# A reordered prelude, a main stage of 64 slots instead of 72, and eight modulation pieces moved into the feed-forward stage

## The edit

- Prelude. VectorE alone builds the B and C stacks (both halves); GpSimd keeps the weight loads and the small copies out of the tables. Only table 0 precedes the norms of quarters 0 and 1; the sums of squares of x 0 to 7 still come during the B loop. Tables 4 to 11 are interleaved on ScalarE with the evictions of quarters 0 and 1. DIAG has eight buffers. The xpos stores come after all B stores. Turns 2 and 3 are cut in halves with strips between them, and the C stacks and strips 4 to 7 fall into the main stage's slots 0 to 3 (before: 5 to 7 in slots 0 to 2).
- Main stage. 64 slots. Slots 8 to 31 run 32 scan steps (four in three slots), slots 32 to 63 one each. Three of four slots hold a `w_ada` piece: 48 pieces in the stage.
- Feed-forward. The last 2,048 columns of `w_ada` (the gate) come as 8 pieces of 1 MB (by the layout of `w_ff1`), multiplied ahead of groups G = 3 to 10 of the first unit; the gate's row form is made at G = 12.
- `PACKET` is 4096 instead of 8192. It alters only the loads of `w_in_v` and `w_glu`, whose rows are 8,192 elements long.

```diff
@@ -205,16 +207,30 @@
 
 
     LAG = 8
-    SLOTS = 64 + LAG
+    SLOTS = 64
+
+    def steps(t):
+
+        if t < LAG:
+            return []
+        return list(range((t - LAG) * 4 // 3, (t - LAG + 1) * 4 // 3)) if t < 32 else [t]
+
+    UB_AT = (0, 6, 12, 18, 24, 32, 40, 48)
 
     def ub_of(t):
 
-        gt, i = divmod(t - LAG + 8, 8)
-        return (gt, i) if 0 <= gt < 8 and i < 4 else None
-
-
-
-    PACKET = 8192
...
+
+
+
+    PACKET = 4096
+
+    def mod_of(t):
+
+        return 3 * (t // 4) + t % 4
 
     def flat(tile):
...
             wanted.append((("u", (t - 32) // 4), t, t + 3))
-        if t < 64:
-            wanted.append((("ada", 32 + t), t, t))
+        if t % 4 < 3:
+            wanted.append((("ada", 32 + mod_of(t)), t, t))
     free_at = [-2, -2, -2, -2, 16]
     held_by = [28, 29, 30, 31, None]
     for (kind, n), need, last in wanted:
...
 
+    GATE_AT, ROWS_AT = 3, 12
     ff1_pieces(0)
     for G in range(NG):
+        if 0 <= G + 1 - GATE_AT < 8:
+            fsrc.append((("gate", G + 1 - GATE_AT, 0), w_gate[G + 1 - GATE_AT]))
         if G + 1 < NG:
             ff1_pieces(G + 1)
...
             e.wait_ge(ac.sem, ac["bt", gt, 1])
             C("st_bt%d" % (gt % 2), 16).inc(
                 e.dma_start(out=rec1_d[4 * gt:4 * gt + 4, :, 0:256].rearrange("g p w -> p g w"),
                             in_=BTS[gt % 2].bitcast(F32).rearrange("p (g w) -> p g w", g=4)), gt)
         xp = C("st_xpos", 16)
-        e.wait_ge(xp.sem, xp[7])
-        for c in range(16):
+        for gt in range(8):
+            e.wait_ge(dv.sem, dv["pos", gt])
+            xp.inc(e.dma_start(out=xpos_d[gt * 128:(gt + 1) * 128, :], in_=XS[gt]), gt)
+
+        def tables(c):
             e.wait_ge(ac.sem, ac["cos", c])
             C("st_tab%d" % (c % 4), 16).inc(e.dma_start(out=rec1_d[2 * c:2 * c + 2, :, 256:772].rearrange("g p w -> p g w"),
                                                         in_=TAB[c % 4].rearrange("p (a g) w n -> p a (g w n)", a=2)), c)
+
+        for c in range(8):
+            tables(c)
+        e.wait_ge(xp.sem, xp[7])
         e.wait_ge(pe_.sem, pe_["T", 0])
         for i in range(8, 12):
             xload(e, i)
+        for c in range(8, 12):
+            tables(c)
+        e.wait_ge(pe_.sem, pe_["T", 1])
+        for i in range(12, 16):
+            xload(e, i)
+        for c in range(12, 16):
+            tables(c)
         for gt in range(8):
             e.wait_ge(dv.sem, dv["cs", gt])
-            e.wait_ge(po.sem, po["cs", gt])
             e.wait_ge(ac.sem, ac["cs", gt])
             C("st_cs%d" % (gt % 2), 16).inc(e.dma_start(out=rec2_d[4 * gt:4 * gt + 4].rearrange("g p x -> p g x"),
                                                         in_=CSB[gt % 2].rearrange("p g d w m -> p g (d w m)")), gt)
-            if gt == 0:
-                e.wait_ge(pe_.sem, pe_["T", 1])
-                for i in range(12, 16):
-                    xload(e, i)
             if gt >= 1:
                 strip_store(e, gt - 1)
         strip_store(e, 7)
...
@@ -446,31 +473,8 @@
         return mm
 
     def pool_start(e):
-        done, dv, ac, ld = C("s_pool"), C("s_dve"), C("s_act"), C("ld_c", 16)
-
-        def tt(out, a, b, op, name=None):
-            done.inc(e.tensor_tensor(out=out, in0=a, in1=b, op=op), name)
-            e.wait_ge(done.sem, done.n)
...
+        done, ac, pe_ = C("s_pool"), C("s_act"), C("s_pe")
+        for i in range(32):
             piece(e, i)
         for c in range(16):
...
-            if gt == 4:
-                pe_ = C("s_pe")
-                e.wait_ge(pe_.sem, pe_["T", 2])
-                C("ld_wv0", 16).inc(e.dma_start(out=flat(WV[0]), in_=w_in_v[0], max_dma_last_dim=PACKET), "wv")
-            if gt >= 5:
-                pool_pieces(e, gt - 4, gt - 3)
...
 
-        mods(0, 3)
+        mods(0, 6)
+        rows(0)
+        mods(6, 7)
         for gt in range(8):
-            rows(gt)
-            mods(3 + 3 * gt, 6 + 3 * gt)
             flip_b(gt)
-        mods(27, 32)
-        turn(0)
-        turn(1)
+            mods(7 + 3 * gt, 8 + 3 * gt)
+            if gt < 7:
+                rows(gt + 1)
+            mods(8 + 3 * gt, 10 + 3 * gt)
+        mods(31, 32)
+        turn(0, 0, 16)
+        turn(1, 0, 16)
         strips(0)
+        turn(2, 0, 8)
         strips(1)
-        turn(2)
+        turn(2, 8, 16)
         strips(2)
+        turn(3, 0, 8)
         strips(3)
-        turn(3)
-        strips(4)
+        turn(3, 8, 16)
         return strips
 
     def act_start(e):
...
                                   bias=HPI), ("cos", c))
+
         start_root(e, 0)
-        turned(e, 0, range(16))
-        act_cs(e, 0)
         start_root(e, 1)
+        for c in range(4):
+            table(c)
+        e.wait_ge(dv.sem, dv["scm"])
+        for n in range(4):
+            turned(e, 0, range(4 * n, 4 * n + 4))
+            table(4 + n)
         for n in range(4):
             turned(e, 1, range(4 * n, 4 * n + 4))
-            if n:
-                squares(e, 7 + n)
-        squares(e, 11)
-        act_cs(e, 1)
+            table(8 + n)
+        for n in range(4):
+            table(12 + n)
+            squares(e, 8 + n)
+        act_cs(e, 0)
         start_root(e, 2)
-        act_cs(e, 2)
         for n in range(4):
             turned(e, 2, range(4 * n, 4 * n + 4))
             squares(e, 12 + n)
+            if n == 1:
+                act_cs(e, 1)
+        act_cs(e, 2)
+        start_root(e, 3)
+        turned(e, 3, range(8))
         act_cs(e, 3)
-        start_root(e, 3)
-        turned(e, 3, range(16))
-        act_cs(e, 4)
+        turned(e, 3, range(8, 16))
 
     def act_cs(e, gt):
         done, dv = C("s_act"), C("s_dve")
...
-                t1, t2 = (x[:, 0:512].rearrange("p (g n h) -> p g n h", g=4, n=8) for x in TV)
-                done.inc(e.tensor_tensor(out=t1, in0=pr, in1=br, op=ALU.mult))
-                step(e.tensor_tensor(out=t2, in0=pi, in1=bi, op=ALU.mult))
+                t = [x[:, 0:512].rearrange("p (g n h) -> p g n h", g=4, n=8) for x in TV + TP]
+                for x, a, b in zip(t, (pr, pi, pr, pi), (br, bi, bi, br)):
+                    done.inc(e.tensor_tensor(out=x, in0=a, in1=b, op=ALU.mult))
+                e.wait_ge(done.sem, done.n)
                 if gt >= 2:
                     e.wait_ge(pe_.sem, pe_["bt", gt - 2, 1])
-                step(e.tensor_tensor(out=BSB[gt % 2][:, :, d, 0, :].rearrange("p g (n h) -> p g n h", n=8), in0=t1, in1=t2,
-                                     op=ALU.subtract), ("bs", gt))
+                for r, op in ((0, ALU.subtract), (1, ALU.add)):
+                    done.inc(e.tensor_tensor(out=BSB[gt % 2][:, :, d, r, :].rearrange("p g (n h) -> p g n h", n=8), in0=t[2 * r],
+                                             in1=t[2 * r + 1], op=op), ("bs", gt))
+                e.wait_ge(done.sem, done.n)
             xl = C("ld_xs%d" % gt, 16)
...
             ix = IDX.unsqueeze(1).to_broadcast([128, 4, 129])
             if c >= 2:
                 e.wait_ge(ac.sem, ac["cos", c - 2])
             tt(TBF[c % 2].rearrange("p (g n) -> p g n", g=4), r8, ix, ALU.mult)
             turns(TBF[c % 2], TBK[c % 2], ("tturn", c), ("tabs", c))
+
+        table(0)
+        start_rms(e, 0, step)
+        start_rms(e, 1, step)
+        for c in range(1, 4):
+            table(c)
         e.wait_ge(pe_.sem, pe_["mod", 31])
         step(e.tensor_copy(out=MODT[:, 0:32, :], in_=PS[0][:, 0:64].rearrange("p (k v) -> p k v", v=2)))
         step(e.scalar_tensor_tensor(out=SCM, in0=MODT[:, 16:32, :], scalar=1.0, in1=GPM.unsqueeze(2).to_broadcast([128, 16, 2]),
                                     op0=ALU.add, op1=ALU.mult), "scm")
-        start_rms(e, 0, step)
+        for c in range(4, 16):
+            table(c)
 
         for gt in range(8):
             for d in range(2):
                 pr, pi, cr, cn = gen_c(gt, d)
-                t1, t2 = (x[:, 0:576].rearrange("p (g n h) -> p g n h", g=4, n=9) for x in TV)
-                done.inc(e.tensor_tensor(out=t1, in0=pr, in1=cr, op=ALU.mult))
-                step(e.tensor_tensor(out=t2, in0=pi, in1=cn, op=ALU.mult))
+                t = [x[:, 0:576].rearrange("p (g n h) -> p g n h", g=4, n=9) for x in TV + TP]
+                for x, a, b in zip(t, (pr, pi, pr, pi), (cr, cn, cn, cr)):
+                    done.inc(e.tensor_tensor(out=x, in0=a, in1=b, op=ALU.mult))
+                e.wait_ge(done.sem, done.n)
                 if gt >= 2 and d == 0:
                     cs_free(e, gt)
                     e.wait_ge(ac.sem, ac["cs", gt - 2])
-                step(e.tensor_tensor(out=CSB[gt % 2][:, :, d, 0, :].rearrange("p g (n h) -> p g n h", n=9), in0=t1, in1=t2,
-                                     op=ALU.add), ("cs", gt))
-            if gt in (0, 2, 4):
-                start_rms(e, 1 + gt // 2, step)
+                for r, op in ((0, ALU.add), (1, ALU.subtract)):
```

(162 more changed lines are left out.)

114 lines of the change are left out of this document (54 added, 60 removed).

## The computation

```python
mod = silu(c) @ w_ada + b_ada          # 2048 -> 6 * 2048: shift_m, scale_m, gate_m, shift_f, scale_f, gate_f
x = x_sample + grid_pos_embed          # latent tokens only
h = rmsnorm(x, g_pre_mix) * (1 + scale_m) + shift_m
u_a, v_a, u_b = split(h @ w_in)
y_a = u_a * (w_s @ rmsnorm(v_a, g_v) + b_s)                  # chunks of 128 positions, 8 heads
h_f, h_b = scan(lam_bar, b_bar, u_b), reverse_scan(...)      # 64 groups, 64 complex states, two directions
y_b = glu(gelu(Re(C h_f) + Re(C h_b) + d * u_b))
x = x + gate_m * rmsnorm(concat(rmsnorm(y_a), rmsnorm(y_b)) @ w_out)
h = rmsnorm(x, g_pre_ffn) * (1 + scale_f) + shift_f
x = x + gate_f * rmsnorm(square(relu(h @ w_ff1)) @ w_ff2)    # d_ff = 8192
```

## Baseline

| what | value |
|---|---|
| time, median of 3 runs (range) | 3128.75 us (3123.34 to 3135.53) |
| time of the profiled execution | 3120.74 us |
| its span, slowest core | 3119.1 us |
| spans of the 8 cores | 3082.5 to 3119.1 us |
| mean granted TensorE clock of the cores | 0.961 to 0.966 |
| PE / DVE / ACT / POOL busy | 87% / 55% / 24% / 21% |
| software queue q0 (the weights) | 207.63 MB, 38.8% of 16 engines' span |
| hardware queue q1 (the rest) | 168.02 MB, 16.7% of 16 engines' span |
| the prelude ends, first `ub` matmul on TensorE | 328.7 us |
| the last `U` matmul | 827.7 us |
| the GLU's first matmul | 887.6 us |

### Profiler output for the unedited kernel

The page is one execution under the profiler, slowest core; times in us unless marked ns, Lnnn a source line. Parts: engine busy times, 40 slices in busy tenths (PEclk is TensorE's granted clock), DMA queues, the critical chain, the costliest instruction groups (busy, mean ns, idle before and its releaser), DMA issues.

```text
span 3119.1 us, 44021 instructions; the slowest of 8 cores (3082.5 to 3119.1 us)
## 1 busy us (share of the span) xinstructions
PE 2698.9 (87%) x14643; PEld 1306.1 (42%) x14899; DVE 1724.5 (55%) x2561; ACT 754.0 (24%) x1377; POOL 656.7 (21%) x569
## 2 busy tenths in 40 slices
PE   1516979988766899999999999999689999999996
PEld 1316534444332444444444444444234444444442
DVE  6865345777758666424454544546424454545547
ACT  1237323433335444330001000012220001000013
POOL 3725312365533222100000000000410000000004
PEclk9998989999878899999999999999889999999998
DMA  9986788877673533544444444445753444444435
GB/s 226 210 207 179 143 166 174 177 160 163 132 203 67 170 129 122 149 72 78 82 70 80 80 70 81 77 72 95 201 148 71 81 77 73 82 74 75 81 68 189
DMA packets 135112, 378.48 MB, mean 121 GB/s; under 512 B 20768, under 2 KB 60512, under 8 KB 122992
## 3 DMA queue, kind: packets, MB, share of 16 engines
q0 software_dynamic: 54640, 207.63, 38.8%
q1 hardware_dynamic: 80256, 168.02, 16.7%
HBM read 508.18 MB, written 75.04 MB: 187 GB/s over the span
## 4 chain that ended last, share of the span: by engine, by line
PE 70%; DVE 10%; DMA 9%; issue 4%; POOL 4%; ACT 2%; SPq 1%; DVEq 0%; ACTq 0%; POOLq 0%
PE PS L1769 27%; PE PS L1794 25%; PE PS L1716 3%; PE PS L1049 3%; PE PS L1060 3%; DMA SB<-w_ada 2%; PE PS L1068 2%; PE PS L584 2%; DMA ys<-SB 1%; POOL SB L1681 1%; POOL SB L1698 1%; DMA SB<-ub 1%; DMA xpos<-SB 1%; DMA SB<-ys 1%; DVE SB L2005 1%
## 5 line engine op out<-in xcount | busy, mean ns | idle before, releaser
L1769 PE MATMUL PS<-SB 128*128 128x512 bf16 x4014 | 884.6, 379 | 5.4 <-ACT SB L1917 1.1
L1794 PE MATMUL PS<-SB 128*128 128x512 bf16 x3762 | 839.2, 382 | 43.1 <-ACT SB L1889 37.3
L2005 DVE TENSOR_TENSOR SB<-PS,SB 128x512 f32<-128x512 f32 x928 | 636.1, 691 | 149.7 <-DVE SB L2005 114.2
L1991 DVE TENSOR_TENSOR SB<-SB 128x512 bf16<-128x512 f32 x256 | 187.1, 732 | 789.6 <-ACT SB L1917 789.6
L1769 PEld LDWEIGHTS PS<-SB 128*128 128x128 bf16 x4096 | 400.7, 98 | 484.1 <-issue 1.5
L1794 PEld LDWEIGHTS PS<-SB 128*128 128x128 bf16 x3840 | 377.0, 98 | 500.6 <-issue 53.5
L1917 ACT ACTIVATE SB<-PS 128x512 f32<-128x512 f32 x256 | 152.5, 597 | 1462.1 <-PE PS L1769 1462.1
L1590 POOL DMA_DIRECT2D SB<-w_ff x128 | 91.5, 715 | 1596.0 <-PE PS L1769 793.5
L1716 PE MATMUL PS<-SB 128*128 128x512 bf16 x1001 | 224.2, 382 | 9.7 <-ACT SB L1492 7.4
L444 PE MATMUL PS<-SB 128*128 128x2 bf16 x1536 | 53.4, 164 | 128.1 <-DMA SB<-w_ada 128.1
L1716 PEld LDWEIGHTS PS<-SB 128*128 128x128 bf16 x1024 | 100.9, 99 | 128.9 <-issue 13.4
(11 more groups left out here) (197 smaller groups left out, 2477.1 us busy)
## 6 DMA issues: line engine op xcount, KB each, us to landing
SB<-w_ff POOLq DMA_DIRECT2D x128, 1024.0 KB, 8.4
SB<-w_ada POOLq DMA_DIRECT2D x96, 512.0 KB, 10.9
SB<-xp SPq DMA_DIRECT2D x16, 1024.0 KB, 6.3
ys<-SB SPq DMA_DIRECT2D x16, 1024.0 KB, 6.1
yp<-SB SPq DMA_DIRECT2D x15, 1024.0 KB, 4.5
SB<-rec SPq DMA_DIRECT2D x32, 386.0 KB, 5.9
rec<-SB SPq DMA_DIRECT2D x16, 516.0 KB, 3.9
SB<-xs SPq DMA_DIRECT2D x8, 1024.0 KB, 38.6
```

What stands on the lines that cost most here:

```text
L1769: mm = e.matmul(PS[(G * 8 + i) % 4][:, :], lhsT=wv[:, k, (cc % 2) * 128:(cc % 2 + 1) * 128], rhs=HTU[u][k][:, th * 512:(th + 1) * 512], st ...
L1794: mm = e.matmul(PS[4 + n % 4][:, :], lhsT=AT[G % 2][:, cc, t * 128:(t + 1) * 128], rhs=wv[:, cc, (nb % 2) * 512:(nb % 2 + 1) * 512], start ...
L1991: done.inc(e.tensor_tensor(out=AT[G % 2][:, cc, th * 512:(th + 1) * 512], in0=R, in1=R, op=ALU.mult), ("sq", G, i))
L2005: done.inc(e.tensor_tensor(out=fsl, in0=PS[bank][:, :], in1=fsl, op=ALU.add), ("f", G, n))
```

## Forecast, written ahead of the run

Idle DMA time was taken to bound the prelude's gain, nearly full TensorE slots 8 to 31 and the feed-forward stage. 3128.75 - 33 - 23 - 3 + 12 = 3081.75, rounded to 3082 us; range 3042 to 3118.

## Timing with the edit

Faster: a run takes 1.3% less time than it did.

| | before | after |
|---|---|---|
| median (fast executions) | 3129 us | 3087.6 us |
| ratio, 95% interval | 1 | 0.9873 (0.9857 to 0.9889) |
| profiled execution | 3120.74 us | 3083.66 us |
| span, slowest core | 3119.1 us | 3082.1 us |
| spans of the 8 cores | 3082.5 to 3119.1 us | 3043.0 to 3082.1 us |

The kernel is 1.27% faster, about 40 us of 3129.

What follows compares the result with a forecast made beforehand.

Steps and rivals of the forecast that it cites:

- Prelude: Before the main stage: turns beside tables, xpos stores later, first turn some 50 us sooner; gain bounded by idle DMA, -33 us.
- the idle DMA time: Prelude, 200 to 240 and 280 to 320 us: DMA idle for 32 us, with a few us more around them.
- Main stage without a tail: Last U matmul to GLU: 60 us, about 22 remain; eight steps more in slots 8 to 31 cost about 15; -23 us.
- what remains after the last U: End of the main stage: about 22 us of last steps, stores and loads back remain.
- Gate pieces: Feed-forward, TensorE full: 256 matmuls cost 9 us, with waits +12; fewer w_ada waits in the main stage's second half, -3.
- The rival, VectorE as the limit: Prelude and main stage: prelude's gain lost, slots 8 to 31 stretched 40 us, near 3150 us; slower by over 0.5%: 0.05.

## Review

### Why the prediction was right, and where it was wrong

The forecast was 3082 us in a range of 3042 to 3118; 3088 us was measured. The total was close by luck: the prelude and the main stage were each forecast about 10 us too good, and the gate pieces, forecast to cost 9 us, gave 14. There is no single cause: the gain of 40 us is the sum of three parts, each measured: the new prelude put alone into the old kernel gave 22 us (ratio 0.9930, interval 0.9909 to 0.9950), the gate pieces moved alone gave 14 us (0.9956, 0.9939 to 0.9973), and with the main stage put back to 72 slots the new kernel had a ratio of 0.9914 instead of 0.9873, so that the 64 slots are worth about 13 us (by the two intervals 2 to 23). The three add up to 49 rather than 40; prelude and gate pieces together gave 27 instead of 36, which the intervals allow, and part of it may be a true overlap, as both relieve the same transfers. Added up over all stages, the traces put the same three parts at 10 (15 in the prelude, 5 of them lost behind it), 16 and 13 us, so their order of size is not settled.

- **Prelude (the first x transposed and normed sooner, other transfers moved behind it), forecast -33 us: right in direction, too large (-18 us by the traces, -22 by the runs).** The first turn came 59 us earlier (168.1 against 227.2 us, medians of the cores), the main stage only 18 us. That the transfers take most of the gain back was forecast, and borne out: with the 8.4 MB of position-embedded x not stored at all the main stage began another 19 us earlier. The mis-sized term is the idle DMA time, of which the forecast took all as usable. Measured, the share rose only from 0.69, 0.77 and 0.51 to 0.83, 0.82 and 0.59 in the three stretches of 40 us from 200 to 320 us. In the last 60 us before the main stage DMA was not full (0.61, 0.51 and 0.67 in stretches of 20 us from 260 us on), and from 275 us on the chain of waits is mostly TensorE's own turns: there the bytes did not set the pace.
  What the forecast left out is the wait for the stores of the decay tables. The first ones stand in SyncE's queue behind 8 MB of position-embedded x, and the last eight behind loads of x that came after all tables before. They landed after 21.1 us in the median instead of 3.9. Three of them, of 31, 19 and 28 us, are in the chain of waits, and with them TensorE's wait for the first C stack, 24 to 28 us in one piece on every core, which comes only after all 16 tables. With the stores of x left out the table stores landed after 11.6 us. With them put between the table stores the main stage began 2 us earlier, but there SyncE itself waited 16 to 19 us for the last of them, so the order is not cleanly tested; table stores ahead of the loads of x were not tried. The Trainium skill (DMA: Bandwidth & Descriptors, "Queues, rings and completion order") says that each DMA engine consumes the descriptors of one ring in their order; the trace agrees as far as it goes, with 21.1 us behind the stores of x and 11.6 without them, but the engines were also busier than in the kernel before, and the two effects are not separated.
- **Main stage without a tail (64 slots instead of 72, the eight last scan steps moved into earlier slots), forecast -23 us: right in mechanism, too large.** The stretch after the last U matmul fell by 28 us (161.1 to 132.9, between the kernel with 72 slots and that with 64), slots 0 to 31 grew by 16 us. The forecast had 38 and 15. The net is -12 by the traces. Mis-sized is what remains after the last U: 36 us to the GLU instead of 22 (809.6 to 845.65 us on the slowest core), of which TensorE spends 16.6 us waiting for GpSimd's queue to drain at the stage's end (`PE PS L1413 <- POOLq L316: 16.6, 1, 16.6` in the view of waits).
- **Gate pieces (the last sixth of the modulation weights loaded and multiplied in the feed-forward stage), forecast +12 us in the feed-forward stage and -3 us in the main stage: the first half right in direction, the second the step that failed.** The feed-forward stage pays 6 to 7 us: 7.6 us of TensorE for the 256 matmuls (forecast 9), with almost none of the 3 us of extra waits. But the fewer pieces in the main stage were priced only in its second half, at 3 us. Moved alone they took 22 us off slots 0 to 31 and 6 us off slots 32 to 63, and the stretch from there to the output projection grew by 4.5 us. In slots 0 to 7 TensorE waited for data that was shuffled through DRAM on nearly full DMA engines (27.7 us from issue to landing on the slowest core). This wait was 15.3 us in the median of the cores and 2.9 us with two pieces fewer in these slots, so it is the larger part of the 22 us; that the missing pieces freed the engines for it is argued, not isolated. The trace of before showed this wait in its chain; it was not followed. So the sign of this part was wrong: -14 us instead of +9.
- **The rival, VectorE as the limit: not met.** It does all stacks now, yet each operation takes half as long (see the last section), and in slots 8 to 31 it is busy 130 of 169 us. In slots 32 to 63 it is busy 222 of 252 us, and they are only 2 us longer than with 72 slots. (By the forecast's own terms this rival comes to 3140 us if the 40 us replace the 15, and to 3155 us if they are added, rather than 3150.)
- **The packet size.** The text before the prediction says that it alters the loads of `w_in_v` and `w_glu` only. That was wrong: the weights' queue went from 54,640 to 105,200 packets for the same 207.63 MB, so nearly all weight loads are cut in two, and its share of the engines' time rose from 38.8% to 41.2%. Put back to 8192, the packets were 54,512 and the ratio 0.9884 (0.9834 to 0.9935) against 0.9873: no difference that these runs resolve.

### What to carry to other kernels

When compute is moved ahead of transfers, the first of it comes forward and the last may hardly follow (here 59 and 18 us): look at what DMA still has to carry until the stage's end, and at what each small transfer on the critical path has ahead of it in its queue. Loads that share full DMA engines with a transfer on the critical path can cost more than their own compute time; here 16 small pieces gave 14 us net by moving to a stage where TensorE was full but DMA was at 0.45. Price a moved transfer where it leaves as carefully as where it arrives.

### What the runs showed of the hardware that was not expected

VectorE's elementwise operations ran about twice as slow while GpSimd worked on similar ones. Before, both engines built the stacks, at these prices (60 to 330 us, slowest core; busy us and mean ns):

```profile
L816 DVE TENSOR_TENSOR SB<-SB 128x512 f32<-128x512 f32 x14 | 22.9, 1634 | 0.0
L815 DVE TENSOR_TENSOR SB<-SB 128x512 f32<-128x512 f32 x14 | 21.0, 1499 | 0.7
...
L850 DVE TENSOR_TENSOR SB<-SB 128x576 f32<-128x576 f32 x12 | 16.3, 1361 | 0.0
```

After, VectorE alone:

```profile
L819 DVE TENSOR_TENSOR SB<-SB 128x512 f32<-128x512 f32 x60 | 37.4, 684 | 0.8
L862 DVE TENSOR_TENSOR SB<-SB 128x576 f32<-128x576 f32 x51 | 35.2, 752 | 0.6
```

684 ns instead of 1499 to 1634 for 128x512, 752 instead of 1361 for 128x576. All 64 operations of each kind took 680 to 694 and 743 to 767 ns on every core. That it is GpSimd's work and not another difference of the kernels is seen within the kernel before, in its timeline, where the same instruction ran once beside a GpSimd operation and once just after GpSimd had finished its own and was issuing loads:

```profile
50.18 2.88 POOL L452 TENSOR_TENSOR SB<-SB 128x512 f32<-128x512 f32 x2
50.51 1.58 DVE L816 TENSOR_TENSOR SB<-SB 128x512 f32<-128x512 f32 x1
55.19 0.68 DVE L816 TENSOR_TENSOR SB<-SB 128x512 f32<-128x512 f32 x1
55.32 1.13 POOL L430 DMA_DIRECT2D SB<-w_ada  x2 [0.60 <-POOL SB L468]
```

So the second engine had brought next to nothing: from 40 to 360 us VectorE is busy 215 us before and 212 us after, with all the stacks (medians of the cores), and GpSimd 166 and 39 us. The 23 us by which VectorE's busy time rises in the whole kernel come after that.

The granted clock of TensorE did not follow its busy time stretch by stretch. In 240 to 280 us of after, with 13.7 us busy, it was 0.54, mostly the lower level of 1.2 GHz; in the 20 us ahead of it, with 2.9 us busy, it was 0.65. But in 200 to 220 us of before, with TensorE idle all the time, it was 1.00. In slots 0 to 7 of core 5, where the wait of 15.2 us vanished with the gate pieces moved alone, it was 1.00 instead of 0.93; TensorE's busy time there fell by 0.9 us only, no more than the 32 matmuls fewer explain (1.1 us, an estimate from 15.4 us for 432). So these runs do not show that the clock gave anything back.
